# A router computed from x1 with scaled weights and a correction by mean and rstd, with experts selected two tiles at a time

### What does this kernel compute?

```python
x = _post_ln(alpha * x + (1.0 + g1[:, None, :]) * y, ln1_g[l], ln1_b[l])       # x1
u = (_layernorm(x) * (1.0 + sc2[:, None, :]) + sh2[:, None, :]).astype(dt)      # u2
...
g_logits = (xt @ w_rg).astype(f32) + b_rg.astype(f32)                           # xt = u2, 4 groups
g_prob = jax.nn.softmax(g_logits, -1)
_, g_idx = lax.top_k(g_logits, 1)
e_logits = ((xt @ w_re).astype(f32) + b_re.astype(f32)).reshape(T, N_GROUPS, EXP_PER_GROUP)
e_in = jnp.take_along_axis(e_logits, g_idx[:, :, None], axis=1)[:, 0]
top_v, top_i = lax.top_k(e_in, TOP_K)
w_pair = jax.nn.softmax(top_v, -1) * g_w
```

### What was edited?

The router's logits come from x1 and not from u2. With m and r the mean and rstd of the second norm, and a and b the modulation's gain and shift, u2 W + c = r (x1 (aW) - m sum(aW)) + (sum(bW) + c). VectorE turns a and b into columns (a product with the identity and a sum), scales the router weights in tile 0, and makes the column sums in tile 1, which TensorE adds up over the partitions with one product. TensorE transposes x1 with a stride of eight elements, ahead of the second half's product and not behind it, and multiplies by aW behind it. VectorE corrects the logits of a tile one tile later, out of two alternating banks of PSUM. The selection becomes a function of two tiles: VectorE runs it for tiles 0 and 1, 2 and 3, 4 and 5 after the first half of tiles 4, 6 and 7, and for the last two tiles behind the barrier. u2 is written in one operation of 1024 elements and is no longer transposed in this stage; it is still stored.

```diff
-                def logits(t):
-                    act.wait_ge(s_l, t + 1)
-                    a.copy(self.lg[:, t, :], ps[:, 6, 0:NG + E]).then_inc(s_le, 1)
...
-                def u2_turn(t):
+                def x1_turn(t):
+                    pe.wait_ge(s_x1, t + 1)
+                    by_k = x1[:, t, :].rearrange("p (q k) -> p k q", k=KD)
                     for half in range(2):
-                        pe.wait_ge(s_u, 2 * t + half + 1)
                         if t > 0:
                             pe.wait_ge(s_uT, 2 * t - 1 + half)
                         for k in range(4 * half, 4 * half + 4):
-                            m = m_.transpose(ps[:, 4 + half, (k % 4) * P:(k % 4 + 1) * P], u2[:, t % 2, k * P:(k + 1) * P], ident)
+                            m = m_.transpose(ps[:, 4 + half, (k % 4) * P:(k % 4 + 1) * P], by_k[:, k, :], ident)
                         m.then_inc(s_ut, 1)
+
+                def router_sums():
+                    pe.wait_ge(s_fold, 1)
+                    m_.matmul(ps[:, 7, 0:2 * (NG + E)], self.c(C_ONE), fold[:].rearrange("p a n -> p (a n)"), start=True, stop=True).then_inc(s_sums, 1)
 
                 def logits(t):
                     if t > 0:
-                        pe.wait_ge(s_le, t)
+                        pe.wait_ge(s_le, max(t - 1, 1))
                     else:
-                        pe.wait_ge(s_w, 32)
+                        pe.wait_ge(s_wm, 1)
                     for k in range(KD):
                         if k % 4 == 0:
                             pe.wait_ge(s_uT, 2 * t + k // 4 + 1)
-                        m = m_.matmul(ps[:, 6, 0:NG + E], uT[:, k, :], wr[:, k, :], start=k == 0, stop=k == KD - 1)
+                        m = m_.matmul(ps[:, 6 + t % 2, 0:NG + E], uT[:, k, :], wm[:, k, :], start=k == 0, stop=k == KD - 1)
                     m.then_inc(s_l, 1)
...
                 turn(0)
@@ -1493,13 +1499,14 @@
                     products(t, 0)
                     if t + 1 < TT:
                         turn(t + 1)
-                    if t > 1:
-                        logits(t - 2)
+                    if t > 0:
+                        x1_turn(t - 1)
                     products(t, 1)
+                    if t == 1:
+                        router_sums()
                     if t > 0:
-                        u2_turn(t - 1)
-                logits(TT - 2)
-                u2_turn(TT - 1)
+                        logits(t - 1)
+                x1_turn(TT - 1)
                 logits(TT - 1)
...
+                def mod_columns(a, row):
+
+                    ch.link(v.tensor_tensor(uT[:], mod[:, row, :].rearrange("p (q k) -> p k q", k=KD), self.c(C_ID).unsqueeze(1).to_broadcast([P, KD, P]), ALU.mult))
+                    ch.link(v.tensor_reduce(mc[:, a], uT[:], AX, ALU.add))
+
+                def scaled_weights():
+                    mod_columns(0, 4)
+                    dve.wait_ge(s_w, 32)
+                    v.tensor_tensor(wm[:], wr[:], mc[:, 0].unsqueeze(2).to_broadcast([P, KD, NG + E]), ALU.mult).then_inc(s_wm, 1)
+                    mod_columns(1, 3)
+
+                def folded_weights():
+                    ch.link(v.tensor_tensor(ws[:], wr[:], mc[:, 1].unsqueeze(2).to_broadcast([P, KD, NG + E]), ALU.mult))
+                    dve.wait_ge(s_wm, 1)
+                    ch.link(v.tensor_reduce(fold[:, 0], wm[:].rearrange("p k n -> p n k"), AX, ALU.add))
+                    v.tensor_reduce(fold[:, 1], ws[:].rearrange("p k n -> p n k"), AX, ALU.add).then_inc(s_fold, 1)
+
+                def router_bias():
+                    dve.wait_ge(s_br, 32)
+                    dve.wait_ge(s_sums, 1)
+                    ch.link(v.tensor_scalar_mul(ncs[:], ps[:, 7, 0:NG + E], -1.0))
+                    ch.link(v.tensor_tensor(bb[:], ps[:, 7, NG + E:2 * (NG + E)], self.br[:], ALU.add))
+
+                def logits(t):
+
+                    dve.wait_ge(s_l, t + 1)
+                    ch.link(v.scalar_tensor_tensor(out=self.lg[:, t, :], in0=ncs[:], scalar=mv2[:, t, 0:1], in1=ps[:, 6 + t % 2, 0:NG + E], op0=ALU.mult, op1=ALU.add))
+                    v.scalar_tensor_tensor(out=self.lg[:, t, :], in0=self.lg[:, t, :], scalar=ve2[:, t, 1:2], in1=bb[:], op0=ALU.mult, op1=ALU.add).then_inc(s_le, 1)
+                    dve.wait_ge(s_le, t + 1)
...
+                        if half == 0 and t == 0:
+                            scaled_weights()
+                        if half == 0 and t == 1:
+                            folded_weights()
+                        if half == 0 and t in (4, 6, 7):
+                            t0 = (0, 2, 4)[(4, 6, 7).index(t)]
+                            self.select(ch.link, bufs, t0, t0 + 2)
+                    factors(mv[:], ve[:], s_v1, s_s1, t)
                     if t == 0:
                         dve.wait_ge(s_row, 32)
-                    gained(z[:], g1[:])
-                    v.scalar_tensor_tensor(out=x1[:, t, :], in0=z[:], scalar=ve[:, 0, 1:2], in1=b1[:], op0=ALU.mult, op1=ALU.add).then_inc(s_x1, 1)
+                    gained(z[:], mv[:, 0:1], g1[:])
+                    v.scalar_tensor_tensor(out=x1[:, t, :], in0=z[:], scalar=ve[:, 1:2], in1=b1[:], op0=ALU.mult, op1=ALU.add).then_inc(s_x1, 1)
                     dve.wait_ge(s_x1, t + 1)
                     for half in range(2):
                         ch.link(v.bn_stats(st[:, half, :], x1[:, t, half * 512:half * 512 + 512]))
-                    factors(1, s_v2, s_s2, t)
-                    gained(x1[:, t, :], mod[:, 4, :])
+                    factors(mv2[:, t], ve2[:, t], s_v2, s_s2, t)
+                    gained(x1[:, t, :], mv2[:, t, 0:1], mod[:, 4, :])
                     if t > 1:
-                        dve.wait_ge(s_ut, 2 * (t - 1))
                         dve.wait_ge(s_st[t % 2], 16 * (t // 2))
-                    for half in range(2):
-                        ks = slice(4 * half, 4 * half + 4)
-                        v.scalar_tensor_tensor(out=u2[:, t % 2, half * 512:half * 512 + 512].rearrange("p (k q) -> p q k", k=4), in0=by_k(z[:])[:, :, ks],
-                                               scalar=ve[:, 1, 1:2], in1=by_k(mod[:, 3, :])[:, :, ks], op0=ALU.mult, op1=ALU.add).then_inc(s_u, 1)
-                    dve.wait_ge(s_u, 2 * t + 2)
-
+                    v.scalar_tensor_tensor(out=u2[:, t % 2, :].rearrange("p (k q) -> p q k", k=KD), in0=by_k(z[:]), scalar=ve2[:, t, 1:2], in1=by_k(mod[:, 3, :]),
+                                           op0=ALU.mult, op1=ALU.add).then_inc(s_u, 1)
+                    dve.wait_ge(s_u, t + 1)
+                    if t == 1:
+                        router_bias()
+                    if t > 0:
+                        logits(t - 1)
+                logits(TT - 1)
...
+    def select(self, lk, bufs, t0, t1):
+
+        v = self.nc.vector
+        gp, gs, em, eq, sel = bufs
+        n, ts = t1 - t0, slice(t0, t1)
+        b3 = lambda ap, m: ap.unsqueeze(2).to_broadcast([P, n, m])
+        im4 = self.c(C_IM99, NG).unsqueeze(1).to_broadcast([P, n, NG])
+        im32 = self.c(C_IM99, E).unsqueeze(1).to_broadcast([P, n, E])
+        gm = self.gm[:, ts]
+        gx, gk, em, eq, gs, sel = gp[:, 0, ts], gp[:, 1, ts], em[:, ts], eq[:, ts], gs[:, ts], sel[:, ts]
+        g4, e32 = self.lg[:, ts, 0:NG], self.lg[:, ts, NG:]
+        lk(v.tensor_reduce(gm, g4, AX, ALU.max))
+        lk(v.tensor_tensor(gx, g4, b3(gm, NG), ALU.is_equal))
+        lk(v.tensor_tensor(gx, gx, im4, ALU.mult))
+        lk(v.tensor_reduce(gs, gx, AX, ALU.min))
+        lk(v.tensor_tensor(gx, im4, b3(gs, NG), ALU.is_equal))
+        lk(v.tensor_scalar(gk, gx, BIG, -BIG, ALU.mult, ALU.add))
+        lk(v.tensor_tensor(em.rearrange("p t (g e) -> p t g e", g=NG), e32.rearrange("p t (g e) -> p t g e", g=NG),
+                           gk.unsqueeze(3).to_broadcast([P, n, NG, EG]), ALU.add))
+        for k in range(2):
+            mk, oh = self.mk[:, k, ts], self.oh[:, k, ts]
+            lk(v.tensor_reduce(mk, em, AX, ALU.max))
+            lk(v.tensor_tensor(eq, em, b3(mk, E), ALU.is_equal))
+            lk(v.tensor_tensor(eq, eq, im32, ALU.mult))
+            lk(v.tensor_reduce(sel, eq, AX, ALU.min))
+            lk(v.tensor_tensor(oh, im32, b3(sel, E), ALU.is_equal))
+            if k == 0:
+                lk(v.scalar_tensor_tensor(out=em, in0=oh, scalar=-100 * BIG, in1=em, op0=ALU.mult, op1=ALU.add))
...
-                im4 = self.c(C_IM99, NG).unsqueeze(1).to_broadcast([P, TT, NG])
-                im32 = self.c(C_IM99, E).unsqueeze(1).to_broadcast([P, TT, E])
-                lk(v.tensor_tensor(self.lg[:], self.lg[:], self.br[:].unsqueeze(1).to_broadcast([P, TT, NG + E]), ALU.add))
-                g4, e32 = self.lg[:, :, 0:NG], self.lg[:, :, NG:]
-
-                lk(v.tensor_reduce(gm[:], g4, AX, ALU.max))
-                lk(v.tensor_tensor(gx[:, 0], g4, b3(gm[:], NG), ALU.is_equal))
-                lk(v.tensor_tensor(gx[:, 0], gx[:, 0], im4, ALU.mult))
-                lk(v.tensor_reduce(gs[:], gx[:, 0], AX, ALU.min))
```

(83 more changed lines are left out.)

### Where does the old version spend its time?

One profiled execution on the slowest core, in us unless ns is written; L12 is line 12 of the kernel. 1 busy time (PEld: TensorE's weight loads), 2 busy tenths in 40 slices (PEclk: granted clock), 3 DMA queues, 4 the chain that ended last, 5 costly groups with the idle time before them and its releaser, 6 DMA issues. The chain is left out here.

```text
span 1550.3 us, 19741 instructions
## 1 busy us (share of the span) xinstructions
PE 1459.2 (94%) x7289; PEld 811.2 (52%) x7290; DVE 563.8 (36%) x1126; ACT 362.3 (23%) x745; POOL 97.0 (6%) x96
## 2 busy tenths in 40 slices
PE   5999999997989899998999489999999999999987
PEld 2555554446868566665555354444444444444443
DVE  1121208457768533334777631111111111111118
ACT  2121213117634344443111111111111111111121
POOL 0000002000000000000000011111111111111110
PEclk8999999999989999999999679999999999999999
DMA  9301002127950200004111289959789889999975
GB/s 357 139 28 41 0 0 35 35 63 203 251 164 1 109 0 0 0 0 147 55 68 64 109 348 397 417 214 396 311 358 395 313 347 390 421 399 385 426 284 211
DMA packets 98613, 305.49 MB, mean 197 GB/s; under 512 B 18241, under 2 KB 53357, under 8 KB 89352
## 3 DMA queue, kind: packets, MB, share of 16 engines
q1 hardware_dynamic: 89880, 287.08, 48.4%
q0 software_dynamic: 8064, 16.80, 3.0%
q10 hardware_dynamic: 624, 1.03, 0.2%
HBM read 289.86 MB, written 25.76 MB: 204 GB/s over the span
## 5 line engine op out<-in xcount | busy, mean ns | idle before, releaser
L390 PE MATMUL ps<-w_in_tok,uT 128*128 128x512 f32 (+2 forms) x512 | 190.2, 532 | 1.9 <-ACT uT L319 1.9
L1807 PE MATMUL ps<-w_down_sb,hidT 128*128 x320 | 153.4, 612 | 0.0
L390 PEld LDWEIGHTS ps<-w_in_tok,uT 128*128 128x128 f32 x512 | 97.3, 191 | 89.3 <-issue 58.7
L1791 PE MATMUL ps<-w_gate_sb,x_slotsT 128*128 x320 | 142.2, 598 | 0.4 <-ACT x_slotsT L1890 0.4
L1791 PE MATMUL ps<-w_up_sb,x_slotsT 128*128 x320 | 140.6, 592 | 0.0
L1467 PE MATMUL ps<-uT,hT 128*128 128x512 f32 x256 | 114.1, 600 | 0.0
L536 PE MATMUL ps<-uT,mod 128*128 128x512 f32 x256 | 112.7, 601 | 0.8 <-PEq L204 0.8
L2044 DVE TENSOR_TENSOR hid<-silu_g,ps 128x512 f32<-128x512 f32 x20 | 13.8, 688 | 258.8 <-PE ps L1791 258.8
L1791 PEld LDWEIGHTS ps<-w_gate_sb,x_slotsT 128*128 128x128 f32 x320 | 61.4, 192 | 77.4 <-issue 77.4
L1791 PEld LDWEIGHTS ps<-w_up_sb,x_slotsT 128*128 128x128 f32 x320 | 60.8, 190 | 76.5 <-issue 76.5
L1807 PEld LDWEIGHTS ps<-w_down_sb,hidT 128*128 128x128 f32 x320 | 55.8, 189 | 65.1 <-issue 64.3
(11 more groups left out here) (390 smaller groups left out, 1835.4 us busy)
## 6 DMA issues: line engine op xcount, KB each, us to landing
light_gate_sb<-in_w_gate SPq DMA_DIRECT2D x20, 2048.0 KB
light_up_sb<-in_w_up SPq DMA_DIRECT2D x20, 2048.0 KB
light_down_sb<-in_w_down SPq DMA_DIRECT2D x20, 2048.0 KB, 15.1
w_gate_sb<-in_w_gate SPq DMA_DIRECT2D x12, 2048.0 KB
w_up_sb<-in_w_up SPq DMA_DIRECT2D x12, 2048.0 KB, 18.1
w_down_sb<-in_w_down SPq DMA_DIRECT2D x12, 2048.0 KB
mod<-in_w_ada SPq DMA_DIRECT2D x8, 1024.0 KB, 8.3
w_ada_late<-in_w_ada SPq DMA_DIRECT2D x8, 1024.0 KB, 7.8
```

Of the source, the lines that this page charges most:

```text
L390: mm = nc.tensor.matmul(ps[:, 2 + g, 0:n], self.uT[:, k, t * P:(t + 1) * P], wt[:, k, c0:c0 + n], start=k == 0, stop=k == KD - 1)
L1791: m = m_.matmul(ps[:, bank, :], xT[:, k, :], wt[:, bass.ds(buf, 1), k, :].rearrange("p a f -> p (a f)"), start=k == 0, stop=k == KD - 1)
L1807: m = m_.matmul(ps[:, 5 + half, :], hT[:, k, :], wd[:, bass.ds(buf, 1), k, half * 512:half * 512 + 512].rearrange("p a f -> p (a f)"), sta ...
```

### What were the times without the change?

| what | before |
|---|---|
| median of three runs | 1552.65 us (1549.85 to 1554.17) |
| the profiled execution's own time | 1552.12 us |
| its span | 1550.3 us |
| PE busy | 1459.2 us (94%) |
| DVE busy | 563.8 us (36%) |
| ACT busy | 362.3 us (23%) |
| output projection, first `w_out` product to the last logits copied | 722.3 to 872.2 us |
| busy in its stretch from 786 to 803 us | PE 17.00, DVE 12.62, ACT 2.74 us of 17.00 |
| a store of one tile of u2, from issue to landing | 2.6 us, median |

### Did it help?

New time over old: 1.0058, so slower.

The changed kernel took 1560.54 us in the median of four executions (1557.31 to 1562.41), and the kernel before 1552.93 us beside them: a ratio of 1.0058, 95% interval 1.0039 to 1.0077. It is slower, by 0.4 to 0.8%. The ratio is not that of the two medians, which is 1.0049. In a later set of more executions the same kernel stood at 1.0043 (1.0029 to 1.0057).

A forecast was written before the change was run, and what follows sets the result against it. TensorE was taken to bound the output projection's middle, its ends being serial. Selection beginning 5 us later less 3.3 gained gave +1.7; with possible strided-transpose cost, +2.4 was expected: 1555.0 us, range 1549.5 to 1560.0.

The forecast's parts named there:

- What bounds the stage: Middle of the output projection: TensorE busy for all of a 17.00 us stretch, VectorE working 12.62 us; the change acts at the serial ends.
- The front: Tiles 0 and 1 of the output projection: VectorE's added passes, fold sums and earlier transposes cost TensorE nearly 4 us.
- The wait for the fold sums: Front of the output projection: the fold sums of tile 1 cost TensorE about 1.6 us more.
- The transposes moved ahead: Front of the output projection: x1's transposes, moved ahead of the product, cost TensorE about 1 us.
- The back: Tiles 6 and 7: selections of about 4.2 us plus 0.4 of corrections in 3.0 us gaps; VectorE ends some 3 us late.
- The part hidden at the barrier: End of the output projection: last logits, not the last u2 store, held the barrier before, hiding about 2 us of delay.
- The gain of the selection: Behind the barrier: selection for two tiles instead of eight takes about 4.7 us instead of 7.95, a gain of 3.3.
- The strided transposes of x1: TensorE in the output projection: a few tenths per tile, some 1 to 3 us more, priced by no row.
- The rival time of 1548.5 us: Output projection: VectorE's additions fit their gaps, early transposes help; 3.3 and about 1 us more kept; chance of faster 0.18.

### Why was the prediction wrong?

It forecast 1555.0 us, a loss of 2.4 us, within 1549.5 to 1560.0, and gave a loss of over 0.3% a chance of 0.28. The kernel took 1560.54 us, 0.4 to 0.6% more than before.

**The main cause** of the loss is the preparation of the router weights that VectorE does in the gaps of tiles 0 and 1. It delays x1 of the first tile, TensorE waits 2.1 us for it in a stage where it otherwise never stops, and the next product then runs partly at the lower clock, 8.6 us instead of 7.0. This is shown by moving its four long passes, 6.5 of the 6.9 us, into an idle time of VectorE ahead of the tiles (the sums of tile 1 then fit into tile 0): the wait and the slow product vanish, the last product starts 4.7 us earlier, and the kernel takes 1.0002 of the time of before (0.9992 to 1.0012) with everything else of the change in place.

Two steps of the prediction failed: what the preparation costs TensorE was mis-sized (nearly 4 us, measured 6.0), and the expert stage was put at nothing (measured 2 to 4 us). From the first `w_out` product to the first gate product of the experts it forecast a loss of 1.7 us (5 less 3.3), and 4.9 was measured. These 4.9 us alone would give about 1557.8 us, still within the range; the 2 to 4 us outside of that stretch carried the time past it.

- **What bounds the stage** was read rightly: TensorE is busy throughout, VectorE has gaps of about 3 us in a tile, and only the two ends of the stage and the lateness of VectorE count.
- **The front, forecast at nearly 4 us, was 6.0.** This is the failed step inside the stage. The prediction had x1 of tile 0 come 2.8 us later and TensorE wait 1 us for it; x1 came 4.3 us later and the wait was 2.1. The product that turns a row into columns reads it with a stride of eight elements and took 2.01 us, where the operation of the same size without that stride, by which it was priced, took 1.22 (that the stride is the reason is likely, but no run changes it alone). The preparation in tile 0 thus took 6.9 us and not 5.5. The fall of the clock behind the wait, 1.6 us on the product and 0.2 on the transposes, was not in the sum at all. The wait for the fold sums, forecast at 1.6, was 0.1 to 0.2, since TensorE was late by then itself. The transposes moved ahead and the sums' product are the 1.2 us that stay when the four passes are moved away. Some 0.3 us is the first product of this execution, which began at a lower clock (9.3 against 9.0 us), in work that the diff does not touch. Counted from start to start against the kernel with the four passes moved away, the wait is 2.3 us, the transposes 0.2, the product with the wait for the sums 1.8, the router's products 0.1 and the first product 0.3; with the 1.2 this is 5.9 of the 6.0.
- **The back**, the selections and corrections in the gaps of the last two tiles, was forecast to make VectorE 3 us later than TensorE, and was 3.3. With the whole selection put behind the barrier the last u2 store came 3.4 us earlier. That mechanism was right.
- **The part hidden at the barrier**, where before the last logits and not the last u2 store came last, was forecast at 2 us and was 2.0: the store came 9.3 us later and the barrier 7.3.
- **The gain of the selection**, of which only two tiles are left behind the barrier, was forecast at 3.3 us and was 2.4 (7.5 to 5.1 us from the barrier to the sum; before, 0.5 of it was the addition of the bias). One `tensor_scalar` of eight elements a partition took 0.93 us, where the same operation took 0.17 in the tiles; it ended with the memset of GpSimd beside it.
- **The strided transposes of x1**, given 1 to 3 us without a row that prices them, cost nothing on TensorE: from the first of eight to the next product it is 0.89 us after and 0.88 before. The forecast of +2.4 had in any case taken in only 0.7 of them (2.4 less 1.7). The rival time of 1548.5 us, which it named as the strongest way to the other side, lay outside of its own range.
- **Outside of the stage** nothing was forecast. The first gate product is 4.9 us later, and the ratios mean 6.7 to 9.0 us of 1552. From the first to the last expert block, both profiles of the changed kernel and that with the first transposes put back took 560.0 to 560.3 us. The kernel before took 555.7, the same with only the buffers added 558.0, with the four passes moved 558.4, with the selection moved 557.7, and with both moved 561.5.

The twenty expert blocks show where that lies. From the third block on they start 29.12 us apart in every profile, except for one interval, the seventeenth, in which TensorE waits for a light expert's weights. The two places, with the total:

| us | first two intervals | seventeenth interval, and its wait | all nineteen |
|---|---|---|---|
| before | 59.9 | 30.0 (0.8) | 555.7 |
| before, with only the buffers added | 60.6 | 31.5 (2.3) | 558.0 |
| changed, the two profiles | 61.1, 61.0 | 33.2, 33.1 (2.5, 2.3) | 560.3, 560.1 |
| changed, the four passes moved ahead | 60.6 | 31.9 (2.7) | 558.4 |
| changed, the selection behind the barrier | 60.6 | 31.2 (2.1) | 557.7 |
| changed, both moved | 60.6 | 35.0 (3.0) | 561.5 |

The wait for weights is thus no mark of the change, as the kernel with only the buffers added has one of 2.3 us too. What differs is the clock. In the changed kernel it was low for 3.4 us at that wait, which costs about 1.6 us, and it was not low there with only the buffers added. At the start of the stage it came back 5.6 us after the first gate product and not 3.1 as before or 3.2 with only the buffers added. The two waits and the clock in the 3.4 us from 1396.8 (changed) and from 1392.4 (only the buffers added):

```profile
1395.91 0.41 PE L1878 MATMUL ps<-light_gate_sb,light_xT 128*32 128x256 f32 x2 [2.47 <-DMA light_up_sb<-in_w_up]
1392.38 0.41 PE L1808 MATMUL ps<-light_gate_sb,light_xT 128*32 128x256 f32 x2 [2.34 <-DMA light_up_sb<-in_w_up]
```

```profile
1396.80:1400.20 3.40, 3.40 (x32) 1.60 (x28) 0.35 (x1) 0.00 (x0) 0.00 (x0) 0.50 0.42 169
1392.40:1395.80 3.40, 3.40 (x56) 1.96 (x60) 0.69 (x1) 0.00 (x0) 0.00 (x0) 1.00 0.59 233
```

Against the kernel with only the buffers added, the first gate product is 4.7 us later in the changed one and the expert stage 2.1 to 2.3 us longer, about 6.9 us or 1.0044 together, which agrees with the 1.0043 of the larger set. That the late stretches of low clock follow from the change is seen and not proven; no run shifts the expert stage alone, and the cause stays open. The place of the buffers is excluded: with them alone the ratio was 1.0002 (0.9992 to 1.0013).

The Trainium skill, page "TensorE: Matmul & The Clock Gate", section "HAM oscillation — how this bites in real kernels", describes a kernel whose TensorE waits for DMA between groups of products: the clock is throttled again and the next group starts cold. The trace agrees for the wait on VectorE at the front, with 0.54 of the clock in the stretch behind the 2.1 us. Not every wait of this case was followed by the lower clock: it stayed up behind that of 2.3 us with only the buffers added.

The memset's part fits the Trainium skill, page "SBUF — State Buffer", section "SBUF: two separate sides": a VectorE operation in a two-port mode and a GpSimd operation take a shared pair of ports under an exclusive lock, and the later one blocks. That this `tensor_scalar` ran in such a mode is not shown by a row, but the times of the changed kernel agree with the lock: GpSimd's memset ends at 878.06, and the VectorE operation that began at 877.16 ends at 878.09.

```profile
877.12 0.94 POOL L1769 MEMSET light_x<- 32x1024 f32 x1
877.16 0.93 DVE L1629 TENSOR_SCALAR g_pick_last<-g_pick_last 128x8 f32<-128x8 f32 x1
```

### What carries over to other kernels?

Work that is put into the gaps of an engine off the critical path has to be held against the gap of that very tile, not against the mean: 6.9 us in a gap of 3 us in the first tile made the bounding engine wait, while 6.5 us of it in an idle 7.0 us ahead of the tiles were free. Price such work by rows with the same access pattern, and reckon with what the clock may take behind a wait of TensorE: here 1.8 us for a wait of 2.1. To shorten the selection behind the barrier by 2.4 us, VectorE did 13 us of it in the gaps of three tiles (4.3 each); as the last tile was among them, the end of the stage came 3.4 us later, and up to the first gate product this cost 0.9 us more than it saved.

### What did the runs show of the hardware?

- A wait of 2.12 us on TensorE was followed by 3.4 us at the lower clock. With one of 3.97 us the clock was low for 10.2 us, the last 8.5 of them behind the wait; with the longer wait the second product of tile 2 started 4.1 us later than with the shorter one (50.9 against 46.8 us from the first product), though the wait itself was only 1.9 us longer.
- Waits of about the same length did not all lower the clock: in the seventeenth interval of the experts it was low for 3.4 us with waits of 2.3 to 2.5 us in three profiles, for 6.8 us with one of 3.0 us, and not at all with waits of 2.1, 2.3 and 2.7 us.
- TensorE transposes of float32 tiles read with a stride of 32 bytes ran at the same pace as contiguous ones (0.89 against 0.88 us for eight), though their weight loads are recorded as longer (0.19 against 0.14 us). On VectorE a `tensor_tensor` of 128x1024 with that stride in one operand took 2.01 us, where one without it took 1.22.
- A `tensor_scalar` of VectorE on 128x8 elements, and one on 128x32 (0.82 us where 0.22 was the time before), lasted until a GpSimd memset beside it was done, while `tensor_tensor` and `tensor_reduce` next to the memsets took their usual 0.16 to 0.19 us.
